# Hybrid decoder layer on 8 cores: x's second tile issued behind the first, g kept for later in place of z, other buffers for the last products, a head of five blocks in one FFN stage

## The edit

- Start: x's second tile goes out as two transfers (kc 0 to 3 on the semaphore x1a, kc 4 to 7 on x1) directly behind those of the first tile, without the wait for the first tile's last part. Weight slot 1 (and 2 and 3 behind it on the same queue) waits for slot 0's landing in place of the sixth part of x. The first norms of half 0 no longer give any product to GpSimd, so ScalarE makes squares alone there and VectorE all eight N2.
- Between the projections of half 0 and FFN 1 of half 1: the TM units kept for later are g of chunks 4 to 7 (before: z and g of chunks 6 and 7), and those done late in the projections are z of chunks 4 to 7 (before: z and g of chunks 4 and 5). The norm of half 1's last tile starts earlier, its squares go to another area, and the recurrence's first loads stand behind that norm's sum.
- HEAD is 5 in FFN 2 of half 0, and 4 elsewhere as before.
- End: the products with g_final for tile 3 and tile 4 of half 1 are written to buffers that the recurrence used (t1, zs, gs, bca), which no store of y reads.

```diff
--- before.py
+++ after.py
@@ -176,20 +176,22 @@
 
 
 def pooled(j, h, ti):
-    if (j, h) == (0, 0) or (j, h, ti) in ((2, 0, 1), (2, 1, 2)):
+    if (j, h) == (0, 0):
+        return (), ()
+    if (j, h, ti) in ((2, 0, 1), (2, 1, 2)):
         return (2, 5, 7), (0, 1, 2, 3)
     if (j, h, ti) in ((1, 0, 1), (1, 1, 2)):
         return (2, 5), (4, 5)
     if (j, h) == (0, 1):
-        return ((5,), (3,)) if ti == 2 else ((), ())
+        return (), ()
     return (2, 5, 7), (4, 5, 6, 7)
 
 
 def pooled_end(h, ti):
     if h == 1 and ti in (1, 3):
-        return (1, 3, 5, 7), (4, 5, 6, 7)
+        return (1, 3, 5, 7), (4, 5, 6, 7) if ti == 1 else (10, 11, 14, 15)
     if ti == 4:
-        return (1, 4), (4, 6)
+        return (1, 4), (12, 13)
     return (), ()
 
 
@@ -231,7 +233,7 @@
     return out
 
 
-HEAD = [4, 4]
+HEAD = {(0, 0): 4, (0, 1): 4, (1, 0): 5, (1, 1): 4}
 
 
 def ffn_units(f, h, norms, last, end=None):
@@ -243,10 +245,10 @@
         ms = list(range(m0, m0 + G))
         if g == 0:
             for ti in range(nt):
-                fa = [(k, f, h, g, m, ti) for m in ms[:HEAD[h]] for k in ("FA", "FU")]
+                fa = [(k, f, h, g, m, ti) for m in ms[:HEAD[f, h]] for k in ("FA", "FU")]
                 n = norms(ti)
                 out += ahead(fa, n, 4) if n and n[0][0] == "NS" else weave(fa, n)
-            ms = ms[HEAD[h]:]
+            ms = ms[HEAD[f, h]:]
         for m in ms:
             for ti in range(nt):
                 out += [("FA", f, h, g, m, ti), ("FU", f, h, g, m, ti)]
@@ -264,7 +266,7 @@
 
 
 
-LATER = [("TM", 0, w, c) for w in "zg" for c in (6, 7)]
+LATER = [("TM", 0, "g", c) for c in (4, 5, 6, 7)]
 FIRST_LOADS = [("LD" + w, 0) for w in ("a", "qkb", "xc", "v", "z", "g")] + [("LS", q) for q in range(3)]
 
 
@@ -288,7 +290,7 @@
 
     xb = [(cc, ti) for cc in range(8) for ti in range(nt)]
     zg = [("TM", h, w, c) for w in "zg" for c in CHUNKS[h]]
-    late = [u for u in zg if nxt and 4 <= u[3] < 6]
+    late = [u for u in zg if nxt and u[2] == "z" and u[3] >= 4]
     other = [("QK", h, b, ti) for b in (2, 3) for ti in range(nt)] + [u for u in zg if u not in late and u not in LATER]
     done = 0
     n = len(xb)
@@ -401,9 +403,10 @@
     o += ffn_units(0, 0, lambda ti: norm(0, 0, ti + 1) if ti + 1 < nA else [], lambda ti: norm(1, 0, ti))
     o.insert(o.index(("N1", 1, 0, 0)) + 1, ("AX",))
     o += proj_units(0, lambda ti: norm(1, 0, nA - 1) if ti == 0 else [], norm(0, 1, 0) + norm(0, 1, 1)[:2])
-    u = ffn_units(0, 1, lambda ti: norm(0, 1, 1)[2:] if ti == 0 else norm(0, 1, 2) if ti == 1 else [], lambda ti: norm(1, 1, ti))
-    k = max(j for j, x in enumerate(u) if x[0] in ("FA", "FU") and x[5] == 0 and x[4] < HEAD[1]) + 1
-    u = weave(u[:k], LATER) + FIRST_LOADS + u[k:]
+    u = ffn_units(0, 1, lambda ti: norm(0, 1, 2)[2:] if ti == 1 else [], lambda ti: norm(1, 1, ti))
+    k = 2 * HEAD[0, 1]
+    head = weave(u[2:4] + LATER[2:] + u[4:k], norm(0, 1, 1)[2:])
+    u = u[:2] + LATER[:2] + norm(0, 1, 2)[:1] + head + norm(0, 1, 2)[1:2] + FIRST_LOADS + u[k:]
     pu = proj_units(1, lambda ti: norm(1, 1, nB - 1) if ti == 0 else [], [])
     k = pu.index(("XH", 1, 0, 0))
     o += merge(u + pu[:k], rec_slots(0, 9)) + pu[k:]
@@ -474,7 +477,7 @@
 
         self.states = {}
         last = {}
-        self.stores = [0] * NOB
+        self.stores = [0] * 16
         slot_of, first_use, last_use = {}, {}, {}
         self.kinds = {}
         xread = [0] * 9
@@ -521,7 +524,7 @@
                 h, ti = u[-2:]
                 i["xr"] = [self.xready.get((h, ti, d), 0) for d in range(8)]
                 i["y1"] = y1pe
-                i["sqm"] = self.at[("N1", 0, 1, 0)]["pe"] + 1 if u == ("NS", 0, 1, 1) else 0
+                i["sqm"] = self.at[("N1", 0, 1, ti - 1)]["pe"] + 1 if u[:3] == ("NS", 0, 1) and ti > 0 else 0
                 i["xfree"] = max(xread[b] for b in cols_of(h, ti))
                 i["sq"], i["pooled"] = [], {}
                 kcs, bufs = pooled(*u[1:]) if k == "NS" else pooled_end(*u[1:])
@@ -807,6 +810,7 @@
         dtA = v3(dtAf, 9)
         t12 = sb("t12", 1024)
         t1, t2 = t12[:, 0:512], t12[:, 512:1024]
+        buf += [t1, t2, zs, gs, bca[:, 0:512], bca[:, 512:1024]]
         dec = sb("dec", 1024, BF16)
         decv = v3(dec, 8)
         xs = sb("xs", 512, BF16)
@@ -858,7 +862,7 @@
                  "ldxc ldqkb ldz ldg lda ldv R gtm decT xsm xsb scT xdt xdtw t2 dST yi yx stm t1 ST STb tz "
                  "ssq ms2 rs2 mty bp eq ek sm qt kt ktm ktc attm attT SGb dSG om sgm SGn ssq4 ms4 rs4 mtg mtm mix "
                  "decG z0 qz0 cm qm bm km sbc gbc syx som supd sgu sdec sadd gadd gmul zero outs").split()
-        names += ["x%d" % i for i in range(1, 5)] + ["xk%d" % i for i in range(8)] + ["w%d" % i for i in range(NR)] + ["ob%d" % i for i in range(NOB)]
+        names += ["x1a"] + ["x%d" % i for i in range(1, 5)] + ["xk%d" % i for i in range(8)] + ["w%d" % i for i in range(NR)] + ["ob%d" % i for i in range(16)]
         names += ["%s%s%d" % (a, b, i) for a in ("ls", "os") for b in "SG" for i in range(NSB)]
         sem = {n: es.enter_context(nc.semaphore("s_" + n)) for n in names}
 
@@ -883,7 +887,7 @@
         xsem = {(0, 0): "x0", (0, 1): "x1", (1, 0): "x2", (1, 1): "x3", (1, 2): "x4"}
 
         rowS = [r[:, 0:176].rearrange("p (s t) -> p s t", s=16) for r in row]
-        N1F = P.at[("N1", 0, 1, 1)]
+        N1F = P.at[("N1", 0, 1, 2)]
         WOE = [P.at[("WO", h, 7, NTILE[h] - 1)]["end"] for h in range(2)]
 
         def last_stores(at, b):
@@ -918,7 +922,7 @@
                 def N1(i, j, h, ti):
                     t0, n, gsl, xsl = xtile(h, ti)
                     at.wait_ge("onesb", 1)
-                    sums(i, (lambda kc: sqm[:, kc, 0:n]) if (j, h) == (0, 1) and ti < 2 else (lambda kc: X[:, kc, xsl]), n)
+                    sums(i, (lambda kc: sqm[:, kc, 0:n]) if (j, h) == (0, 1) else (lambda kc: X[:, kc, xsl]), n)
 
                 def Y1(i, h, ti):
                     n = xtile(h, ti)[1]
@@ -1160,7 +1164,7 @@
                 def squares(i, h, ti, dst, gcol):
                     t0, n, gsl, xsl = xtile(h, ti)
                     for kc in range(8):
-                        at.wait_ge("xk%d" % kc if (h, ti) == (0, 0) else xsem[(h, min(ti, NTILE[h] - 1))], 16)
+                        at.wait_ge("xk%d" % kc if (h, ti) == (0, 0) else "x1a" if (h, ti) == (0, 1) and kc < 4 else xsem[(h, min(ti, NTILE[h] - 1))], 16)
                         at.wait_ge("dv", i["xr"][kc])
                         act(dst(kc), xT[:, kc, gsl], AF.Square).then_inc(sem["ac"], 1)
                         if kc in i["pooled"]:
@@ -1172,7 +1176,7 @@
 
                 def NS(i, j, h, ti):
                     t0, n, gsl, xsl = xtile(h, ti)
-                    if (j, h) == (0, 1) and ti < 2:
+                    if (j, h) == (0, 1):
                         at.wait_ge("pe", i["sqm"])
                         squares(i, h, ti, lambda kc: sqm[:, kc, 0:n], (PV_G1, PV_GM, PV_G2)[j])
                     else:
@@ -1680,7 +1684,7 @@
                     if s >= NR:
                         at.wait_ge("pe", P.slot_rel[P.prev[s]])
                     elif s == 1:
-                        at.wait_ge("xk5", 16)
+                        at.wait_ge("w0", 16)
                     elif s == 4:
                         at.wait_ge("x1", 16)
                     e.dma_start(out=slotv(s)[:, 0:cols], in_=wst_d[src, :, 0:cols]).then_inc(sem["w%d" % P.place[s]], 16)
@@ -1947,10 +1951,11 @@
                         e.dma_start(out=cst, in_=consts_d).then_inc(sem["consts"], 16)
                         e.dma_start(out=wgk2[0:16, :], in_=wgk2_d).then_inc(sem["wgk"], 16)
                         e.dma_start(out=ch, in_=sconv_d.rearrange("p (k s) -> p k s", k=8)).then_inc(sem["conv"], 16)
+                    c = xtile(h, ti)[2]
                     if (h, ti) == (0, 1):
-                        at.wait_ge("xk7", 16)
-                    if (h, ti) != (0, 0):
-                        c = xtile(h, ti)[2]
+                        e.dma_start(out=xT[:, 0:4, c], in_=xv[:, 0:4, c]).then_inc(sem["x1a"], 16)
+                        e.dma_start(out=xT[:, 4:8, c], in_=xv[:, 4:8, c]).then_inc(sem["x1"], 16)
+                    elif (h, ti) != (0, 0):
                         e.dma_start(out=xT[:, :, c], in_=xv[:, :, c]).then_inc(sem[n], 16)
                 dense = dict(Y2=Y2, GA=GA, AT=AT, QK=QK, XF=XF, TM=TM, XT=XT)
                 rec = dict(LDa=LDa, LDxc=LDxc, LDqkb=LDqkb, LDv=LDv, LDz=LDz, LDg=LDg, LS=LS, SQa=SQa, SQb=SQb, y=y, om=om)
@@ -1959,7 +1964,7 @@
                         dense[u[0]](P.at[u], *u[1:])
                     elif u[0] in rec:
                         rec[u[0]](*u[1:])
-                for b in range(NOB):
+                for b in range(16):
                     at.wait_ge("ob%d" % b, 16 * P.stores[b])
                 for b in "SG":
                     for k in range(NSB):
```

## The program it belongs to

```python
def _layer(x, ...):                       # DEPTH = 1, D_MODEL = 1024, D_FF = 2816
    x = x + 0.5 * _swiglu(_rms(x, g_ffn1), w_ffn1_in, w_ffn1_out)
    mix, new_state = _mixer(_rms(x, g_mix), ...)     # [ssd | gla] of h @ w_in, then @ w_out
    x = x + mix
    x = x + 0.5 * _swiglu(_rms(x, g_ffn2), w_ffn2_in, w_ffn2_out)
    return x, new_state

def _rms(x, w):
    return x * rsqrt(mean(x * x, -1) + EPS) * w

def _swiglu(x, w_up, w_down):
    gate, up = split(x @ w_up, 2)
    return (silu(gate) * up) @ w_down

def _mixer(h, ...):
    z, xbc, dt, q, k, v, g, gk_lr = _split(h @ w_in, ...)
    # causal conv and silu of xbc, chunked SSD scan; y = rms(y * silu(z))
    # chunked gated linear attention of q, k, v;      o = rms(o) * silu(g)
    return concat(y, o) @ w_out, new_state

y_prompt, y_sample = _rms(xp, g_final), _rms(xs, g_final)
```

## Where the time went without the edit

| | before |
|---|---|
| median of 3 runs | 1480.57 us (1480.56 to 1482.66) |
| the profiled execution | 1483.24 us, span of its slowest core 1481.7 us |
| spans of the 8 cores | 1481.7, 1473.3, 1472.7, 1473.3, 1475.9, 1473.7, 1471.3, 1468.2 us |
| granted clock of the 8 cores | 0.975 to 0.979 |

### One profiled run, no edit

How to read it: one execution, slowest core, us unless ns; L and a number is a source line. 1 busy time by engine, 2 the same in 40 slices (tenths; PEclk the granted TensorE clock), 3 DMA queues, 4 the chain that set the end, 5 groups by cost and what they waited for, 6 DMA issues and landing times.

```text
span 1481.7 us, 25365 instructions; the slowest of 8 cores (1468.2 to 1481.7 us)
## 1 busy us (share of the span) xinstructions
PE 1366.2 (92%) x7789; PEld 721.7 (49%) x7789; DVE 864.0 (58%) x1606; ACT 543.3 (37%) x1270; POOL 391.7 (26%) x519
## 2 busy tenths in 40 slices
PE   3699999899779999999889998999999999999994
PEld 1244444344346566666445433444444555665663
DVE  1343454547548667677855646767577554454655
ACT  2401011568343233434657553332433432103024
POOL 2100000201134344444510434444444220000002
PEclk9799999999899999999999998999999999999998
DMA  7844534466478855574465764756663333534513
GB/s 170 211 75 79 85 55 73 71 159 153 123 170 199 205 128 118 109 150 101 84 148 154 176 121 88 156 116 125 121 143 74 70 69 57 111 74 81 118 40 129
DMA packets 107938, 173.62 MB, mean 117 GB/s; under 512 B 26376, under 2 KB 63264, under 8 KB 107808
## 3 DMA queue, kind: packets, MB, share of 16 engines
q0 software_dynamic: 26784, 86.16, 35.7%
q1 hardware_dynamic: 81024, 85.84, 18.6%
HBM read 219.95 MB, written 38.16 MB: 174 GB/s over the span
## 4 chain that ended last, share of the span: by engine, by line
PE 74%; DVE 8%; DMA 6%; ACT 5%; issue 5%; POOL 1%; SPq 1%; DVEq 0%; ACTq 0%; POOLq 0%
PE pd L900 71%; PE pr L900 2%; DMA b_x<-xT 2%; DVE b_xn L1416 2%; DVE b_buf L1416 1%; ACT b_buf L1158 1%; DVE b_x L1416 1%; DMA b_buf<-st_ssd 1%; DMA b_qkb<-qkb_t 1%; ACT L1158 1%; DVE b_gT L1416 1%; DMA xc_t<-b_buf 1%; DVE b_xdt L1413 1%; DMA qkb_t<-b_buf 1%; ACT b_dec L1158 1%
## 5 line engine op out<-in xcount | busy, mean ns | idle before, releaser
L900 PE MATMUL pd<-b_xn,b_ring 128*128 128x384 bf16 (+2 forms) x4040 | 785.6, 352 | 43.4 <-DVE b_xn L1416 27.3
L900 PEld LDWEIGHTS pd<-b_xn,b_ring 128*128 128x128 bf16 (+1 forms) x4040 | 395.2, 99 | 405.0 <-issue 79.3
L1158 ACT ACTIVATE b_buf<-pd 128x384 f32<-128x384 f32 (+1 forms) x274 | 147.4, 539 | 535.6 <-PE pd L900 518.6
L900 PE MATMUL pd<-b_gT,b_ring 128*128 128x384 bf16 (+2 forms) x1800 | 337.8, 345 | 5.9 <-DVE b_x L1416 3.2
L1416 DVE SCALAR_TENSOR_TENSOR b_buf<-b_buf,pd 128x384 f32<-128x384 f32 (+1 forms) x220 | 133.4, 606 | 327.6 <-ACT b_buf L1158 327.5
L1686 POOL DMA_DIRECT2D b_ring<-wst x186 | 104.7, 563 | 680.4 <-PE pd L900 629.8
L900 PEld LDWEIGHTS pd<-b_gT,b_ring 128*128 128x128 bf16 x1800 | 173.2, 98 | 154.5 <-issue 12.9
L1416 DVE SCALAR_TENSOR_TENSOR b_x<-pd,b_x 128x384 f32<-128x384 f32 (+2 forms) x328 | 190.9, 596 | 78.2 <-PE pd L900 77.2
L1413 DVE TENSOR_TENSOR b_gT<-b_buf,pd 128x384 bf16<-128x384 f32 (+1 forms) x220 | 133.2, 606 | 41.8 <-PE pd L900 33.5
L900 PE MATMUL pd<-b_ring,b_xn 128*128 128x512 bf16 x408 | 95.7, 382 | 0.5 <-DVE b_x L1416 0.5
L1416 DVE SCALAR_TENSOR_TENSOR b_xn<-b_x,b_pv,b_rstd 128x384 bf16<-128x384 f32 (+1 forms) x85 | 76.9, 927 | 25.3 <-ACT b_rstd L1158 24.3
(11 more groups left out here) (146 smaller groups left out, 1079.3 us busy)
## 6 DMA issues: line engine op xcount, KB each, us to landing
b_ring<-wst POOLq DMA_DIRECT2D x120, 512.0 KB, 6.8
b_ring<-wst POOLq DMA_DIRECT2D x32, 384.0 KB, 5.1
b_ring<-wst POOLq DMA_DIRECT2D x32, 320.0 KB, 5.2
zg_t<-b_buf SPq DMA_DIRECT2D x34, 256.0 KB, 3.7
b_bca<-acum_t SPq DMA_DIRECT2D x17, 512.0 KB, 6.5
b_qkb<-qkb_t SPq DMA_DIRECT2D x17, 384.0 KB, 6.1
b_x<-xT SPq DMA_DIRECT2D x3, 1536.0 KB, 17.1
b_xc<-xc_t SPq DMA_DIRECT2D x17, 256.0 KB, 4.3
```

Source lines behind the costliest of these rows:

```text
L900: return e.matmul(out, lhsT=lhsT, rhs=rhs, start=start, stop=stop)
L1158: return e.activation(out=out, in_=in_, func=func, **kw)
```

## A guess before measuring

TensorE, busy 92% of the span, was taken to bound the kernel. Start 9, between the halves 8 and end 5 us less made 22, less 1 for what hides behind other waits: 1460 us, range 1450 to 1471.

## On the chip

Change in run time: -1.5%.

The changed kernel takes 1459.45 us, the median of 4 runs (1455.73 to 1461.51), against 1481.38 us before in 4 runs. The ratio is 0.9848, with a 95% interval from 0.9827 to 0.9870: 21.9 us less. Executions in which four of the eight cores ran at a lower granted clock and over 1% longer than the other four are left out of all times and ratios here. The profiled execution took 1461.51 us, and the page shows its slowest core, again core 0.

What follows compares the result with a forecast made beforehand.

Steps and rivals of the forecast that it cites:

- The start: Up to TensorE's restart behind x's second tile: earlier landing, less work before tanh and a shorter restart, 9 us less in sum.
- The 4 us less of work between landing and tanh: Start: four squares already done when x's second tile lands and three products with the weight gone, some 4 us less.
- the restart at half clock: Start: TensorE's 8 matmuls in 3.57 us should shrink too, but VectorE gets eight N2 for five; no separate size.
- Between the halves: Between the halves: weight-block wait of 7.4 us gone and perhaps 1 us from the last tile's earlier norm, 8 us less.
- the step that gave the swap all the credit: Between the halves: with only g kept, two more ring slots come free earlier, so the 7.4 us weight-block wait goes.
- of that norm the forecast expected 1 us: Between the halves: the last tile's earlier norm returns perhaps 1 us of 9.4 us waited for the normalised input.
- The head of five blocks: FFN 2 of half 0: the head of five was counted as nothing.
- The end: Last stretch: ScalarE no longer waits 3.63 and 6.00 us for stores of y to free buffers, 5 us less.
- The first wait: End: ScalarE's 3.63 us wait for stores of y, partly covered by VectorE's work, returns 1 to 2 us.
- The second: End: of ScalarE's 6.00 us wait for stores of y, about 4 us are returned.
- the forecast's bound by x: End: without the second wait the last squares are bound by x, ready at 1466.63, so about 4 of 6 us remain.
- The way to the other side: Whole kernel: x's first tile delayed 5 us, ring wait reappearing, last stores queued on one queue: 1485 us; slower 0.02.

## Afterwards

### Why the prediction of 1460 us held, and which of its steps did not

**The main cause.** TensorE sets the time, and three stretches in which it stood waiting became shorter: by 7.7 us up to its restart behind x's second tile, by 6.9 us between the halves, and by 7.3 us at the end (medians over the cores), of which 3.0 us were given back behind the start. The kernel went from 1481.4 to 1459.5 us, a ratio of 0.9848 (0.9827 to 0.9870). With the end's buffers alone put back it took 1467.4 to 1468.6 us (0.9897, 0.9878 to 0.9917: 7.3 us more). With x's transfers alone put back it took 1464.3 us (0.9873, 0.9855 to 0.9891: 3.7 us more, the intervals overlap), and TensorE started again 5.5 us later.

**The start: 9 us forecast, 4.7 us kept.** The forecast reasoned that x's second tile, issued ten us earlier, would land 4 us earlier, since it shares the transfers with weights. It landed 4.5 us earlier (37.09 to 32.60). The 4 us less of work between landing and tanh were right too: TensorE restarted 7.7 us sooner on the median core and 8.4 us on the slowest. Two things failed. The forecast counted on the restart at half clock to shrink, and it didn't: the eight matmuls took 3.57 us before and 3.56 us after. And it left out what the clock does later. The stretch to the first projection of half 0 grew by 1.4 us and the next, to the first matmul on dt, by 1.6 us.

In the first of them TensorE is idle only 0.3 us longer (4.6 and 4.9 us, medians), so VectorE's list, eight normalised parts for each of the first two tiles where it had five, which the forecast named, costs no more than that. The clock is granted at half for 7.8 us of the stretch before and 10.4 us after, and TensorE's busy time grew from 229.0 to 230.2 us. With three products put back on GpSimd the restart was 1.8 us later, the idle time 4.9 us again, and the stretch 0.8 us shorter, with 9.1 us at half. The kernel as a whole took 1458.6 us with them (0.9823, 0.9803 to 0.9843), so that taking them away is worth anything isn't shown. Four kernels with the change's code up to there took 234.4 to 235.1 us, so the size of this term is uncertain by half of itself.

The second growth is TensorE's clock too. The two timelines below show the same eighteen matmuls behind the first projection of half 0, in the kernel before and in the changed one:

```profile
283.96 0.59 PE L900 MATMUL pd<-b_xn,b_ring 128*40 128x512 bf16 x2 [1.27 <-DVE b_xn L1416]
284.49 3.63 PE L900 MATMUL pd<-b_ring,b_xn 128*128 128x512 bf16 x16
```

```profile
276.55 0.92 PE L904 MATMUL pd<-b_xn,b_ring 128*40 128x512 bf16 x2 [1.27 <-DVE b_xn L1420]
277.40 4.94 PE L904 MATMUL pd<-b_ring,b_xn 128*128 128x512 bf16 x16
```

The same sixteen take 3.63 us in one and 4.94 us in the other, and the two ahead of them 0.59 and 0.92 us; that is 1.64 us, the whole growth of the stretch. The views of these six microseconds in the changed kernel and in the one before give the granted clock, third from the end of each row:

```profile
276.00:282.00 6.00, 5.45 (x18) 2.06 (x19) 0.40 (x1) 1.63 (x3) 0.00 (x0) 0.72 0.18 24
```

```profile
283.50:289.50 6.00, 5.54 (x26) 2.45 (x26) 0.32 (x1) 2.13 (x4) 0.00 (x0) 1.00 0.15 38
```

It is 0.72 against 1.00: for a part of them TensorE was at the lower of its two levels, 1.2 GHz. Both kernels had been busy for 200 us and then waited 1.8, 0.9 and 1.3 us for VectorE. Before, 6 of 8 cores kept the high level there. One fell 0.2 us ahead of the first projection, while TensorE was waiting for VectorE anyway, and lost nothing; one fell 3.9 us behind it and lost 1.6 us. With the change all 8 lost 1.6 us or more. That is not the change's doing alone: in three other kernels with the same code up to there (the end's buffers put back, a head of four blocks, the last tile's norm at its old place) 7 of 24 cores lost nothing. With x's transfers put back 5 of 8 lost nothing, one that kept the high level and four that fell early. The waits ahead of it are the same, so they alone do not decide it; what else does was not isolated. A forecast can put a price of 1.6 us and a chance on it.

**Between the halves: 8 us forecast, 6.9 us measured; the step that gave the swap all the credit failed.** The swap is that of z and g of two chunks, kept for later, for g of four. The forecast said that with only g kept for later two ring slots come free sooner and the wait of 7.4 us for a weight block goes, for 7 of the 8 us. The wait went, on all cores, and z's slots did come free sooner: the pair of weights behind them was issued at 395.06 us before and at 373.92 us after. TensorE's idle time in the stretch fell from 19.3 to 13.5 us; the rest of the 6.9 us is clock, granted at half for 20.5 us of it before and 13.7 us after. But with z and g kept as before and the rest of the change in place, the stretch took 112.0 us (on the six cores with a clock of 0.978 or more), against 115.1 with the whole change and 122.0 before. The rest of the change alone thus does what the swap was credited with. What it does there can be read from that kernel's trace: both kept z products stand directly behind the first two units, where the old order had the second one (at 392.62 us) behind two further units of the FFN, so the pair of weights was issued at 382.11 us and the wait was 2.4 us on core 0. The issues of that pair, in the kernel before, in the changed one, and in the changed one with z and g kept as before:

```profile
395.06 1.12 POOL L1686 DMA_DIRECT2D b_ring<-wst  x2 [11.00 <-PE pd L900]
```

```profile
373.92 1.12 POOL L1690 DMA_DIRECT2D b_ring<-wst  x2 [2.36 <-PE pd L904]
```

```profile
382.11 1.12 POOL L1690 DMA_DIRECT2D b_ring<-wst  x2 [5.24 <-PE pd L904]
```

With g kept and the last tile's norm at its old place the stretch took 115.15 us: of that norm the forecast expected 1 us, and it is worth nothing that shows. So the wait was removed twice over. The swap takes the last 2.4 us of it, and TensorE waits instead behind ScalarE, which waits for stores of z and g to free its buffers (4.36 and 2.61 us; TensorE 4.0 us behind the gate's product). ScalarE waits for such stores without the swap too, 12.1 us on core 0, but there only 0 to 4.4 us of it reaches TensorE, against 3.0 to 9.1 us on the cores of the changed kernel and 0.6 to 4.1 us before. So in this kernel the swap makes the stretch no shorter, and by that trace some 3 us longer. Whether the swap alone would have brought the gain in the old order was not run and stays open. What the forecast missed is that the diff also puts the kept units together at the head, which with the earlier norm is enough without the swap; that their place is enough without the earlier norm too is argued from the issue times and was not run.

**The head of five blocks: nothing forecast, nothing shown.** With four blocks the ratio was 0.9852 against 0.9848. The stretch of FFN 2 of half 0 is 2.4 us shorter than before on the median core, but it varies between 309.0 and 311.7 us among kernels that all have five blocks. TensorE's idle time in it fell only from 20.26 to 19.55 us (19.83 with four blocks); the time at half clock fell from 11.9 to 8.5 us (11.9 with four blocks). So most of the 2.4 us is clock.

**The end: 5 us forecast, 7.3 us measured.** The mechanism was right: two waits of ScalarE for stores of y, 3.63 and 6.00 us, stood on the path that sets the end, and both go. Both terms were set too low. The first wait was to return 1 to 2 us, and 1 went into the sum: the last part of x was ready at 1466.63 us before and at 1450.09 us after, 16.54 us sooner, where the last tile's second FFN product began 14.54 us sooner (1449.80 and 1435.26), so the first returned 2.0. The second was to return 4, and it returned 5.1: from the last part of x to the last rstd it was 6.12 us before and 1.05 us after. The rows, before and after:

```profile
1466.02 0.61 DVE L1416 SCALAR_TENSOR_TENSOR b_x<-pd,b_x 128x192 f32<-128x192 f32 x2
1472.75 0.42 ACT L1158 ACTIVATE b_rstd<-pd,b_epst 128x192 f32<-128x192 f32 x1 [0.67 <-PE pd L900]
```

```profile
1449.48 0.61 DVE L1420 SCALAR_TENSOR_TENSOR b_x<-pd,b_x 128x192 f32<-128x192 f32 x2
1451.14 0.42 ACT L1162 ACTIVATE b_rstd<-pd,b_epst 128x192 f32<-128x192 f32 x1 [0.59 <-PE pd L904]
```

Of the 5.1 us, 3.1 are the wait beyond x, from 1466.63 to its end at 1469.77, which is all that the forecast's bound by x gives. The other 1.9 us are work: the two products and six squares that stood behind the wait, and their sums, took 3.0 us until 1472.75. Without the wait most of them run while x is still coming, and 1.05 us are left. The forecast had no term for them.

**The sum.** 22 us less 1 for what hides elsewhere was forecast. Start and end missed by 4.3 us down and 2.3 us up, the middle by 1.1 us, and FFN 2 of half 0 brought 2.4 us that no step had. The total came out close because these cancel, which is luck.

**The way to the other side,** weights that delay x's first tile by 5 us, a wait for the ring that comes back one block later, and last stores that queue up, did not happen: ScalarE began the last three squares of the first tile at 16.30 us and the first normalised part came at 20.57 us, where it had been 20.90 us before; between the halves TensorE waits for the ring on no core; and the last stretch is 7.3 us shorter.

One rule on GpSimd and VectorE can be held against the start. In the kernel before, VectorE's first five normalised parts took 6.43 us beside GpSimd's three, 1.29 us each; alone, eight took 5.39 us, 0.67 us each:

```profile
20.90 6.43 DVE L1416 SCALAR_TENSOR_TENSOR b_xn<-b_x,b_pv,b_rstd 128x512 bf16<-128x512 f32 x5 [19.50 <-ACT b_rstd L1158]
21.00 5.11 POOL L1676 TENSOR_TENSOR b_xn<-b_buf,b_rstd 128x512 bf16<-128x512 f32 x3 [2.95 <-ACT b_rstd L1158]
```

```profile
20.57 5.39 DVE L1420 SCALAR_TENSOR_TENSOR b_xn<-b_x,b_pv,b_rstd 128x512 bf16<-128x512 f32 x8 [19.17 <-ACT b_rstd L1162]
```

The Trainium skill, "SBUF — State Buffer", section "SBUF: two separate sides", states that VectorE with two operands in SBUF and a GpSimd operation that reads SBUF take turns on one pair of ports, each for a whole instruction. These rows agree: each of VectorE's parts took nearly twice as long beside GpSimd, and all eight came sooner from VectorE alone. On TensorE's time this shows nothing, as it waits for x's second tile behind them.

### What to carry to other kernels

When products that hold weight slots are put off into the next stage, place them together at its head: in a kernel that did this, and had one norm earlier, a wait of 7.4 us was down to 2.4 us, and keeping no product of z for later brought nothing more. Where an in-order engine copies into a buffer that a store still reads, a buffer that nobody uses takes the wait away: 9.6 us of waits went here and 7.3 us were gained. An estimate of it should count, beside the wait beyond the last input, the work behind the wait that can then run while that input is still coming (1.9 us here). Before a stretch that became shorter is put down to the edit, look at its clock: of 2.4 us in one stretch here, TensorE's idle time made 0.7. Check a forecast stretch by stretch, since a right total can hide two wrong terms.

### What the runs showed that was not expected

- The clock step costs nothing or 1.6 us and more, by where it falls. The stretch from the first projection to the dt matmul took 41.5 us or 43.1 to 43.5 us on every core of every kernel here that was at the full clock otherwise, and nothing between. Where 3.4 us at the lower level began 0.1 to 0.2 us ahead of the first projection (8 cores), TensorE was waiting for VectorE in them anyway, and the stretch took 41.5 us as without them. Where they began 4 us later, nothing hid them.
- Ten us of earlier issue brought 4.5 us of earlier landing. Between first and last landing of x's second tile as two transfers lie 4.4 us (28.16 to 32.60), while the three weight blocks were being moved beside it.
